# A hybrid layer on eight cores: the u projection fed by two weight loads and four x buffers, and two retention tiles moved ahead of the first step of the state recurrence

## The chip, the cores and the metric

One Trainium2 chip; all eight of its cores run the same program on different data. The metric is the device time of the slowest core, in microseconds (us).

## What is computed

One decoder layer. Each token's row x (2048 wide) is normalised and projected by w_in (2048 x 5120) into the input u of a state-space mixer (S5) and into q, k, v and g of a retention mixer; then come the output projection and a SwiGLU feed-forward network. Cut to what matters here:

```python
h = rms_norm(x, norm_mix)
proj = h @ w_in
u, q, k, v, g = jnp.split(proj, [S5_WIDTH, S5_WIDTH + RET_WIDTH, ...], axis=-1)   # 1024 columns each

# S5: 64 groups of 16 channels, each drives a complex diagonal state of 64
bu = jnp.einsum('nlgh,gph->lngp', ug.astype(jnp.complex64), b_bar)
_, xs = lax.associative_scan(_lin_combine, (a, bu), axis=0)
y = jnp.einsum('lngp,ghp->nlgh', xs, c).real + d * u
y = gelu(y) * sigmoid(gelu(y) @ w_glu + b_glu)

# retention, chunkwise: 8 heads of 128, r decays from chunk to chunk
o = (qc @ kc.T * mask) @ vc + (qc @ r) * q_decay
r_new = r * chunk_decay + (kc * k_decay).T @ vc
```

The sequence has 2048 positions and a core owns 1024 of them; states that reach into its half come from the first half, which every core therefore projects too.

## The kernel before, in words

Each core works on NT = 17 tiles of 128 tokens: tiles 0 to 7 are the half of the sequence ahead of its own, 8 to 15 its own, 16 a sample tile. The program is written by hand, one instruction stream per engine, with semaphores between them; each stream runs in the order in which it is written. Three stages matter.

**The u projection** (`turn`, `project`, the loops `for t in range(21)` and `range(22)`). SP loads tile t of x into one of two buffers `xa`. ScalarE squares it (`norm_act_head`, with the square root behind), VectorE scales it into `hb` (`norm_dve_scale`; below, a norm), TensorE transposes it (`turn`), and ScalarE evicts the transposes into a place of `ring` (`turned_out`, six tiles in two groups of three) and SP writes them to memory (hT_d). `project(g, ct)` multiplies group g of three tiles (the last, 5, has two) with block ct of 128 of the 1024 u columns, 16 matmuls. `projected(step)` says which of the eight blocks of a group stand in which step: 0 to 2, 3 to 5, then 6 and 7. TensorE does the first ahead of the step's tile and the others behind it. The u weights are four loads `wblk` of 256 columns, asked for by GpSimd, the DMA turning them from f32 into bf16. A projection's result is evicted into uT by ScalarE (even ct) or by VectorE (odd ct, a cast), a step later.

VectorE also makes the operators of the recurrence in this stage. `coefficients()` once, then eight blocks of each kind: `state_in_op` (a W block, at the steps in `W_AT`) forms products and writes them to the single buffer `Bp`, which TensorE transposes one step later, behind that step's projections, and ScalarE evicts into Wop; `state_out_op` (a C block, steps in `C_AT`) writes Cop. Ahead of writing Bp it has

```python
products(Bb, ct * 4, 8)
if ct:
    v.wait_ge(s_wt, 2 * ct)
```

that is, it waits until the previous block is transposed.

**The recurrence** has four steps `cp` of 16 state groups. TensorE forms inputs (`state_in(cp, part, x)`, with Wop), ScalarE evicts them, VectorE rotates, scans and writes the states `Xb`, and TensorE makes six output blocks (`out(cp, g)`), each with its GELU on ScalarE. TensorE fills its time between them with **the retention prefix**: 32 tiles `pre_tile(n)` (four pairs of heads, eight token tiles each), 16 matmuls of 512 columns, from `hTx` buffers read back from hT_d and weights `xw`, two halves of 8 x 512 a pair. ScalarE evicts k and v (`pre_evict`), VectorE rotates k (`pre_rotate`), and TensorE multiplies them (`pre_state(n - 1)`, behind tile n). `XFROM` says with which tile each step begins. Many of these buffers lie over others that are no longer read, and so the loads wait for counts of finished work (s_si state inputs, s_k kernels Kop, s_y output blocks, x_p prefix tiles).

**Behind it**, from about 473 us on, come glu, the retention of the core's own tiles, output projection and feed-forward network, which the diff leaves alone but for the name of one helper.

## Time and profile before

| | |
|---|---|
| timed runs | 2003.23, 2007.80, 2043.58 us; median 2007.8 |
| profiled execution | 2002.63 us, of which the span of the slowest core is 2001.1 us |
| spans of the eight cores | 1987.0 to 2001.1 us |
| TensorE, span share | 1838.6 us busy, 92% |
| VectorE | 845.2 us, 42% |
| ScalarE | 463.0 us, 23% |
| GpSimd | 291.5 us, 15% |
| software queue (weights) | 263200 packets, 111.16 MB |
| hardware queue | 44928 packets, 94.65 MB |

The shares are means over the whole span; TensorE's is near full in the feed-forward network, which has over half of the time, and far lower in the first 300 us, where the edit lies. DVE, ACT, POOL and PE in the rows below are VectorE, ScalarE, GpSimd and TensorE; L is the line in the kernel before.

### The profile page before, as it was taken

The page shows a single profiled execution, that of the slowest core. Times are in us where ns is not written, and L with a number is a line of the kernel's source. Part 1 is how long each engine was busy: PE and PEld are TensorE (multiplying, and loading weights), DVE is VectorE, ACT ScalarE, POOL GpSimd, SP SyncE. Part 2 cuts the span into 40 slices and gives each one's busy share as a digit, 9 for nine tenths or more (in the row PEclk, how much of TensorE's full clock was granted, in tenths as well). Part 3 has the DMA queues.
Part 4 walks back from the last instruction along what each step waited for, and adds up shares of the span by engine and source line. Part 5 has one row for each costly group of instructions (what it writes and reads, how often), then busy time and mean ns, then how long its engine had stood idle before and what let it go on. Part 6 is the DMA issues. An engine that isn't in the chain of part 4 may idle for free.

```text
span 2001.1 us, 32412 instructions; the slowest of 8 cores (1987.0 to 2001.1 us)
## 1 busy us (share of the span) xinstructions
PE 1838.6 (92%) x12056; PEld 1007.9 (50%) x12056; DVE 845.2 (42%) x1566; ACT 463.0 (23%) x1091; POOL 291.5 (15%) x293
## 2 busy tenths in 40 slices
PE   1899467889999999799999999999999999999997
PEld 1556333445454554345655554554555455545653
DVE  6588886883455555225251123113211311231136
ACT  3554532223344444113200000000000000000024
POOL 3001201010233322010112200220121012101100
PEclk9999678999999999899999999999999999999999
DMA  9752328794746746671749862984498278809614
GB/s 224 188 159 95 58 74 153 158 219 147 88 55 73 98 66 139 169 91 18 105 43 133 112 93 32 137 117 53 77 133 107 22 111 113 113 1 127 64 36 155
DMA packets 308282, 207.88 MB, mean 104 GB/s; under 512 B 203040, under 2 KB 279200, under 8 KB 304416
## 3 DMA queue, kind: packets, MB, share of 16 engines
q0 software_dynamic: 263200, 111.16, 46.9%
q1 hardware_dynamic: 44928, 94.65, 15.1%
q8 instruction: 99, 1.62, 0.3%
q14 instruction: 55, 0.45, 0.1%
HBM read 289.12 MB, written 27.82 MB: 158 GB/s over the span
## 4 chain that ended last, share of the span: by engine, by line
PE 58%; ACT 0%; DVE 0%; issue 0%; DVEq 0%; ACTq 0%
PE ps L1528 34%; PE ps L1553 17%; PE ps L1505 6%; PE ps L270 0%; PE ps L1541 0%; DVE yo L1584 0%; ACT sqs L1658 0%; ACT mixT L302 0%; DVE xn L1563 0%; ACT small L1665 0%; DVE small L1576 0%; DVE small L1573 0%; ACTq L1657 0%; ACTq L1661 0%; DVEq L1583 0%
## 5 line engine op out<-in xcount | busy, mean ns | idle before, releaser
L1528 PE MATMUL ps<-mixT,wgu 128*128 128x384 bf16 x4224 | 689.0, 326 | 1.5 <-ACT mixT L302 1.3
L1528 PEld LDWEIGHTS ps<-mixT,wgu 128*128 128x128 bf16 x4224 | 413.1, 98 | 275.9 <-issue 1.8
L1553 PE MATMUL ps<-w,actT 128*128 128x512 bf16 x1584 | 342.9, 379 | 0.0
L1615 DVE TENSOR_TENSOR actT<-sil,ps 128x384 bf16<-128x384 f32 x132 | 73.2, 554 | 598.2 <-ACT sil L1652 598.2
L1563 DVE TENSOR_TENSOR xn<-xn,ps 128x512 f32<-128x512 f32 x252 | 171.0, 687 | 241.8 <-PE ps L1553 158.2
L1652 ACT ACTIVATE sil<-ps 128x384 f32<-128x384 f32 x132 | 64.8, 491 | 899.4 <-PE ps L1528 899.4
L1553 PEld LDWEIGHTS ps<-w,actT 128*128 128x128 bf16 x1584 | 155.0, 98 | 186.3
L1479 POOL DMA_DIRECT2D wgu<-w_f x88 | 101.0, 1153 | 596.5 <-PE ps L1528 533.2
L417 PE MATMUL ps<-ring,wblk 128*128 128x384 bf16 (+1 forms) x768 | 128.1, 327 | 23.1 <-ACT ring L573 14.3
L1199 PE MATMUL ps<-wqg,hTo 128*128 128x512 bf16 x576 | 135.8, 379 | 0.0
L513 PE MATMUL ps<-xw,hTx 128*128 128x512 bf16 x512 | 122.0, 394 | 14.6 <-DMA xw<-w_in 10.4
L1505 PE MATMUL ps<-wo,mixT 128*128 128x512 bf16 x576 | 128.0, 384 | 1.0 <-PEq L1119 1.0
L417 PEld LDWEIGHTS ps<-ring,wblk 128*128 128x128 bf16 x768 | 75.8, 100 | 68.0 <-issue 30.7
L1505 PEld LDWEIGHTS ps<-wo,mixT 128*128 128x128 bf16 x576 | 56.6, 99 | 69.5 <-issue 4.6
L513 PEld LDWEIGHTS ps<-xw,hTx 128*128 128x128 bf16 x512 | 49.2, 101 | 76.1 <-issue 24.6
L1199 PEld LDWEIGHTS ps<-wqg,hTo 128*128 128x128 bf16 x576 | 53.3, 98 | 51.5
L1186 PE MATMUL ps<-xw,hTo 128*128 128x512 bf16 x288 | 64.9, 379 | 1.9 <-PEq L1068 1.9
L1186 PE MATMUL ps<-wkv,hTo 128*128 128x512 bf16 x288 | 65.1, 379 | 0.0
L1486 POOL DMA_DIRECT2D w<-w_f x11 | 8.2, 751 | 329.0 <-PE ps L1553 268.4
L404 PE MATMUL ps<-ident,hb 128*128 128x128 bf16 x272 | 20.4, 235 | 36.7 <-DVE hb L282 35.4
L1143 POOL TENSOR_TENSOR gs<-sg,gnw_t 128x256 f32<-128x256 f32 x36 | 30.0, 834 | 134.5 <-ACT sg L1357 134.5
L460 PE MATMUL ps<-uT,Wop 32*128 32x144 bf16 (+1 forms) x1024 | 24.5, 262 | 26.5 <-ACT wzp L608 14.6
(229 smaller groups left out, 1651.7 us busy)
## 6 DMA issues: line engine op xcount, KB each, us to landing
wgu<-w_f POOLq DMA_DIRECT2D x88, 512.0 KB, 9.0
w<-w_f POOLq DMA_DIRECT2D x11, 2048.0 KB, 17.4
xa<-xs SPq DMA_DIRECT2D x17, 1024.0 KB, 7.2
hTx<-hT_d SPq DMA_DIRECT2D x32, 512.0 KB, 5.3
xw<-w_in POOLq DMA_DIRECT2D x20, 512.0 KB, 10.6
xn<-xs SPq DMA_DIRECT2D x9, 1024.0 KB, 8.5
y<-yo SPq DMA_DIRECT2D x18, 512.0 KB, 3.4
hT_d<-ring SPq DMA_DIRECT2D x17, 512.0 KB, 6.8
```

Of the source, the lines that this page charges most:

```text
L417: ins = pe.matmul(ps[m % 4][:, 0:nt * 128], wblk[ct // 2][:, k, ct % 2 * 128:ct % 2 * 128 + 128], ring[g % 2][:, 0:nt, k, :], start=(k == ...
L513: ins = pe.matmul(ps[5 + n % 2][:], hTx[XSLOT[n]][:, k, :], xw[pi][k // 8][:, k % 8, :], start=(k == 0), stop=(k == 15))
L1143: g.tensor_tensor(out=gs[m % 2][:], in0=sg[m % 2][:], in1=gnw_t[:, hp * 256:hp * 256 + 256], op=ALU.mult).then_inc(g_gs, 1)
L1186: ins = pe.matmul(ps[n % 2][:], hTo[:, r, k, :], wkv[hp % 2][k // 8][:, k % 8, :], start=(k == 0), stop=(k == 15))
L1199: ins = pe.matmul(ps[2 + n % 2][:], hTo[:, r, k, :], wqg[hp % 2][half][:, k % 8, :], start=(k == 0), stop=(k == 15))
L1479: g.dma_start(out=wgu[fc % 3][:, :, x, :], in_=w_f1[:, c0:c0 + 128].rearrange("(k p) c -> p k c", p=128)).then_inc(s_wgu[fc % 3], 16)
L1505: ins = pe.matmul(ps[n % 4][:], mixT[:, k, ri * 128:(ri + 1) * 128], wout(hf, k, cb), start=(k == 0), stop=(k == 15))
L1528: ins = pe.matmul(ps[pb + x][:, 0:cn], wgu[fc % 3][:, k, x, :], h2T[:, k, c0:c0 + cn], start=(k == 0), stop=(k == 15))
L1553: ins = pe.matmul(ps[4 + cb][:], actT[k][:, ri * 128:(ri + 1) * 128], w2[k // 4][:, k % 4, cb * 512:(cb + 1) * 512], start=(k == 0), stop= ...
L1563: v.tensor_tensor(out=xn[:, ri, c0:c0 + 512], in0=xn[:, ri, c0:c0 + 512], in1=ps[bank][:], op=ALU.add).then_inc(s_out, 1)
L1615: v.tensor_tensor(out=actT[fi][:, c0:c0 + cn], in0=sil[n % 2][:], in1=ps[(n % 2) * 2 + 1][:, 0:cn], op=ALU.mult).then_inc(s_act, 1)
L1652: a.activation(out=sil[n % 2][:], in_=ps[(n % 2) * 2][:, 0:384], func=AF.Silu).then_inc(s_sil, 1)
```

## The change

1. The u weights come in two loads of 512 columns instead of four of 256.
2. There are four x buffers for the first eight tiles. SP asks for tiles 2 and 3 at the start; further ones only once the first weight block has landed. The state-out source `cst_t` is asked for behind them.
3. Group 0 is projected in two halves: blocks 0 to 3 in step 3, 4 to 7 in step 5. In other groups the number of projections ahead of a tile's transposes changes.
4. The W blocks stand in steps 3, 4, 5, 6, 8, 10, 12, 14 (before 2, 4, ... 16), the C blocks in 7, 9, 11, 13, 17 to 20 (before 9, 11, 13, 15, 17 to 20). Tile 0 is normed ahead of the second half of the coefficient chain, and `coefficients()` stands in step 2.
5. ScalarE evicts the previous tile's transposes ahead of the square root of the next.
6. In the recurrence tiles 0 and 1 of the prefix stand ahead of the first output block; steps hold 10, 10, 8, 2 tiles behind that, where they held 10, 10, 9, 3. Some state inputs of step 2 move behind the sixth output block of step 0. The hTx buffers are eight, in other places and another order; the second half of xw[0] no longer waits for Kop, and the halves of xw[1] change order. The two PSUM banks of the prefix are exchanged.

```diff
-        wblk = [sb("wblk%d" % i, [128, 16, 256], BF16) for i in range(4)]
+        wblk = [sb("wblk%d" % i, [128, 16, 512], BF16) for i in range(2)]
...
-        xa = [at(base + 86016 + 8192 * i, "xa%d" % i, [128, D]) for i in range(2)]
+        xa = [at(base + o, "xa%d" % i, [128, D]) for i, o in enumerate((86016, 94208, 51200, 59392))]
+        XA = [t % 4 if t < 8 else t % 2 for t in range(NT)]
+        XN = [XA[:t + 1].count(XA[t]) for t in range(NT)]
...
-            (base + 34816, mix_base + 27648), (base + 67584, base + 43008),
+            (base + 34816, mix_base + 24576), (base + 67584, base + 43008),
...
         hTx = [at(o, "hTx%d" % i, [128, 16, 128], BF16) for i, o in enumerate(
-            (base, base + 4096, base + 8704, base + 12800, mix_base + 23040, base + 43008, base + 47104))]
-        XSLOT = [4 + i % 3 if i < 6 else i % 2 if i < 16 else i % 4 for i in range(32)]
+            (base, base + 4096, base + 8704, base + 12800, mix_base + 32768, mix_base + 18432, base + 43008, base + 47104))]
+        XSLOT = [(5, 4, 6, 7, 4, 0, 1, 4, 0, 1, 4)[i] if i < 11 else (i + 1) % 2 if i < 18 else (i + 3) % 4 for i in range(32)]
+        XLAST = [max([-1] + [j for j in range(i) if XSLOT[j] == XSLOT[i]]) for i in range(32)]
...
-        XFROM = [0, 10, 20, 29, 32]
+        XFROM = [2, 12, 22, 30, 32]
+        BEHIND = [(0, 2, 4), range(6), range(6), (0, 1)]
...
         def projected(step):
 
+            if step < 6:
+                return {3: [(0, ct) for ct in range(4)], 5: [(0, ct) for ct in range(4, 8)]}.get(step, [])
             g, r = divmod(step - 3, 3)
             return [(g, ct) for ct in ((0, 1, 2), (3, 4, 5), (6, 7))[r]] if 0 <= g < 6 else []
...
-        W_AT = [2, 4, 6, 8, 10, 12, 14, 16]
-        C_AT = [9, 11, 13, 15, 17, 18, 19, 20]
+        W_AT = [3, 4, 5, 6, 8, 10, 12, 14]
+        C_AT = [7, 9, 11, 13, 17, 18, 19, 20]
...
-        def norm_act_head(a, t, x_t, hbt, n):
+        def norm_act_square(a, t, x_t, hbt, n):
             if t >= 2:
                 a.wait_ge(n["tp"], 2 * (t - 1))
             if t:
                 a.wait_ge(n["rec"], t)
             a.activation(out=hbt, in_=x_t, func=AF.Square, accum_out=small[:, 0:1]).then_inc(n["sq"], 1)
+
+        def norm_act_sqrt(a, t, n):
             a.wait_ge(n["ms"], t + 1)
             a.activation(out=small[:, 3:4], in_=small[:, 1:2], func=AF.Sqrt).then_inc(n["sqrt"], 1)
...
-                sp.dma_start(out=cst_t[:], in_=cst).then_inc(s_bc, 16)
+                sp.dma_start(out=xa[2][:], in_=xs[2]).then_inc(s_xa[2], 16)
+                sp.dma_start(out=xa[3][:], in_=xs[3]).then_inc(s_xa[3], 16)
+                sp.dma_start(out=cst_t[:], in_=cst).then_inc(s_misc, 16)
...
-                    if t + 2 < NT:
+                    if t == 0:
+                        sp.wait_ge(s_wblk[0], 16)
+                    nxt = [t + 4] if t < 4 else [8, 9][t - 4:t - 3] if t < 6 else [t + 2] if 8 <= t < NT - 2 else []
+                    for u in nxt:
                         sp.wait_ge(n1["hb"], t + 1)
-                        sp.dma_start(out=xa[t % 2][:], in_=xs[t + 2]).then_inc(s_xa[t % 2], 16)
+                        sp.dma_start(out=xa[XA[u]][:], in_=xs[u]).then_inc(s_xa[XA[u]], 16)
...
-                    if n in (1, 2):
-                        sp.wait_ge(s_si, 6 + n)
-                    elif n in (3, 4, 5):
-                        sp.wait_ge(x_p, n - 2)
-                    elif n in (6, 7):
+                    if n == 1:
+                        sp.wait_ge(s_k, 8)
+                    elif n in (2, 3):
+                        sp.wait_ge(s_si, 5 + n)
+                    elif n in (5, 6):
                         sp.wait_ge(s_y, 6)
-                    elif n in (18, 19):
+                    elif n in (19, 20):
                         sp.wait_ge(s_y, 12)
                     elif n:
-                        sp.wait_ge(x_p, n - 1 if n < 18 else n - 3)
+                        sp.wait_ge(x_p, XLAST[n] + 1)
...
-                for i in range(4):
-                    g.dma_start(out=wblk[i][:], in_=w_in[:, i * 256:(i + 1) * 256].rearrange(
+                for i in range(2):
+                    g.dma_start(out=wblk[i][:], in_=w_in[:, i * 512:(i + 1) * 512].rearrange(
...
-                g.wait_ge(s_k, 8)
                 for i in range(6):
                     g.wait_ge(s_hst[i], 16 * (3 if i < 5 else 2))
                 load_half(g, xw[0], s_kvw[1], XPAIR[0], 0, 1)
+                g.wait_ge(s_si, 8)
+                g.wait_ge(x_p, 4)
+                load_half(g, xw[1], s_kvw[0], XPAIR[1], 0, 1)
                 g.wait_ge(s_y, 6)
                 load_half(g, xw[1], s_kvw[0], XPAIR[1], 0, 0)
-                g.wait_ge(x_p, 6)
-                load_half(g, xw[1], s_kvw[0], XPAIR[1], 0, 1)
                 g.wait_ge(x_p, 8)
...
                 for t in range(21):
                     todo = projected(t)
-                    if todo:
-                        project(*todo[0])
+                    while todo and (t == 3 and len(todo) > 2 or t > 6 and t % 3 and len(todo) > 2 - (t % 3 == 2)):
+                        project(*todo.pop(0))
                     if t < NT:
                         turn(t)
-                    for g, ct in todo[1:]:
+                    for g, ct in todo:
                         project(g, ct)
...
                 state_in(1, 0, 0)
+                pre_tile(0)
                 state_in(1, 0, 1)
+                pre_tile(1)
                 state_in(1, 1, 0)
                 for cp in range(4):
                     n = XFROM[cp]
                     for g in range(6):
-                        if g == 4 and cp < 2:
-                            state_in(cp + 2, 0, 1)
-                        if g == 5 and cp < 2:
-                            state_in(cp + 2, 1, 0)
+                        if cp == 1 and g == 4:
+                            state_in(3, 0, 1)
+                        if cp == 1 and g == 5:
+                            state_in(3, 1, 0)
                         out(cp, g)
-                        if n + g < XFROM[cp + 1]:
-                            pre_tile(n + g)
+                        if g in BEHIND[cp]:
+                            pre_tile(n)
+                            n += 1
                         if g == 0 and cp < 3:
                             state_in(cp + 1, 1, 1)
                         if g == 1 and cp < 2:
                             state_in(cp + 2, 0, 0)
-                    for i in range(n + 6, XFROM[cp + 1]):
+                    if cp == 0:
+                        state_in(2, 0, 1)
+                        pre_tile(n)
+                        n += 1
+                        state_in(2, 1, 0)
+                    for i in range(n, XFROM[cp + 1]):
...
                 for t in range(22):
                     if t < NT:
-                        a.wait_ge(s_xa[t % 2], 16 * (t // 2 + 1))
-                        norm_act_head(a, t, xa[t % 2][:], hb[t % 2][:], n1)
+                        a.wait_ge(s_xa[XA[t]], 16 * XN[t])
+                        norm_act_square(a, t, xa[XA[t]][:], hb[t % 2][:], n1)
+                        if t < 3:
+                            norm_act_sqrt(a, t, n1)
                     if 0 < t <= NT:
                         turned_out(t - 1)
+                    if 3 <= t < NT:
+                        norm_act_sqrt(a, t, n1)
                     u_out(t - 1)
...
+                pre_evict(0)
                 evict(1, 0, 0)
                 evict(1, 0, 1)
+                pre_evict(1)
                 for cp in range(4):
                     n = XFROM[cp]
                     if cp < 3:
                         evict(cp + 1, 1, 0)
                     for g in range(6):
+                        if cp == 1 and g == 4:
+                            evict(3, 0, 0)
+                            evict(3, 0, 1)
                         gelu(cp, g)
-                        if n + g < XFROM[cp + 1]:
-                            pre_evict(n + g)
+                        if g in BEHIND[cp]:
+                            pre_evict(n)
+                            n += 1
                         if g == 0 and cp < 3:
                             evict(cp + 1, 1, 1)
-                        if g == 3 and cp < 2:
-                            evict(cp + 2, 0, 0)
-                            evict(cp + 2, 0, 1)
-                    for i in range(n + 6, XFROM[cp + 1]):
+                    if cp == 0:
+                        evict(2, 0, 0)
+                        evict(2, 0, 1)
+                    for i in range(n, XFROM[cp + 1]):
...
+                v.wait_ge(s_gam, 16)
+                norm_dve_scale(v, 0, xa[0][:], hb[0][:], gam[:], n1)
...
-                    if t < NT:
-                        norm_dve_scale(v, t, xa[t % 2][:], hb[t % 2][:], gam[:], n1)
-                    if t == 1:
+                    if 0 < t < NT:
+                        norm_dve_scale(v, t, xa[XA[t]][:], hb[t % 2][:], gam[:], n1)
+                    if t == 2:
                         coefficients()
...
+                    if cp == 1:
+                        n -= 2
...
-                    if cp:
-                        pre_rotate(n + 6)
+                    pre_rotate(n + 6 if cp else 2)
```

TensorE at the start, in rows of the order of its stream (hb is a normed tile to be transposed, ring times wblk a projection, Bp the transposes of a W block). Before, from the first transposes of Bp, at the end of step 3, on:

```order
L439 MATMUL ps<-ident,Bp 128x128 x16
L417 MATMUL ps<-ring_67,wblk_51 128x384 x16
L404 MATMUL ps<-ident,hb_65 128x128 x16
L417 MATMUL ps<-ring_67,wblk_52 128x384 x32
L417 MATMUL ps<-ring_67,wblk_53 128x384 x16
L404 MATMUL ps<-ident,hb_66 128x128 x16
L417 MATMUL ps<-ring_67,wblk_53 128x384 x16
L439 MATMUL ps<-ident,Bp 128x128 x16
```

and now, from the transposes of tile 3, in the middle of step 3, on:

```order
L417 MATMUL ps<-ident,hb_66 128x128 x16
L430 MATMUL ps<-ring_67,wblk_50 128x384 x32
L417 MATMUL ps<-ident,hb_65 128x128 x16
L452 MATMUL ps<-ident,Bp 128x128 x16
L417 MATMUL ps<-ident,hb_66 128x128 x16
L430 MATMUL ps<-ring_67,wblk_51 128x384 x64
L452 MATMUL ps<-ident,Bp 128x128 x16
L417 MATMUL ps<-ident,hb_65 128x128 x16
L430 MATMUL ps<-ring_68,wblk_50 128x384 x48
```

The projections of group 0 stand together in two steps, and those with the second block (wblk_51) stand ahead of the next transposes of Bp.

VectorE around its third W block (L275 or L281 begin a norm; the cast is a projection's eviction; W_tr is the count of transposed Bp halves, u_mm that of projections). Before:

```order
L817 CAST uT<-ps 128x3x8x16 [waits u_mm] x2
L275 TENSOR_SCALAR small<-small 128x1 [waits n1_sq]
L278 RECIPROCAL small<-small 128x1 [waits n1_sqrt]
L282 SCALAR_TENSOR_TENSOR hb_65<-xa_63,small,gam 128x2048 [waits n1_rec,n1_tp]
L817 CAST uT<-ps 128x3x8x16 [waits u_mm]
L775 TENSOR_TENSOR pr_58<-Bb,LPr 128x4x128 [waits ops_steps]
L776 TENSOR_TENSOR pr_59<-Bb,LPi 128x4x128
L777 TENSOR_TENSOR pr_60<-Bb,LPi 128x4x128
L778 TENSOR_TENSOR pr_61<-Bb,LPr 128x4x128
L789 TENSOR_TENSOR Bp<-pr_58,pr_59 64x4x8x16 [waits ops_steps,W_tr]
```

and now:

```order
L288 SCALAR_TENSOR_TENSOR hb_66<-xa_62,small,gam 128x2048 [waits n1_rec,n1_tp]
L807 TENSOR_TENSOR pr_56<-Bb,LPr 128x4x128 [waits ops_steps]
L808 TENSOR_TENSOR pr_57<-Bb,LPi 128x4x128
L809 TENSOR_TENSOR pr_58<-Bb,LPi 128x4x128
L810 TENSOR_TENSOR pr_59<-Bb,LPr 128x4x128
L821 TENSOR_TENSOR Bp<-pr_56,pr_57 64x4x8x16 [waits ops_steps,W_tr]
L822 TENSOR_TENSOR Bp<-pr_58,pr_59 64x4x8x16
L821 TENSOR_TENSOR Bp<-pr_56,pr_57 64x4x8x16
L822 TENSOR_TENSOR Bp<-pr_58,pr_59 64x4x8x16
L281 TENSOR_SCALAR small<-small 128x1 [waits Bp_done,n1_sq]
```

The W block stands directly behind norm five, without a norm and casts of group 0 between, and norm six behind it.

TensorE in the recurrence, from the products for Kop on (Wop are state inputs, diag, Kop and Xb an output block, xw a prefix tile, xkh its state). Before:

```order
L532 MATMUL ps<-Cop,Bq 32x256 x64
L460 MATMUL ps<-uT,Wop 128x128 x128
L460 MATMUL ps<-uT,Wop 128x144 x64
L476 MATMUL ps<-uT,diag 128x432 x2
L480 MATMUL ps<-uT,Kop 128x432
L480 MATMUL ps<-uT,Kop 128x288
L480 MATMUL ps<-uT,Kop 128x144
L486 MATMUL ps<-Xb,Cop 32x144 x24
L513 MATMUL ps<-xw_0_108,hTx_126 128x512 x8
L513 MATMUL ps<-xw_1_109,hTx_126 128x512 x8
```

and now:

```order
L545 MATMUL ps<-Cop,Bq 32x256 x64
L473 MATMUL ps<-uT,Wop 128x128 x64
L526 MATMUL ps<-xw_0_108,hTx_127 128x512 x8
L526 MATMUL ps<-xw_1_109,hTx_127 128x512 x8
L473 MATMUL ps<-uT,Wop 128x128 x64
L526 MATMUL ps<-xw_0_108,hTx_126 128x512 x8
L526 MATMUL ps<-xw_1_109,hTx_126 128x512 x8
L513 MATMUL ps<-xvh_90,xkh_88 128x128 x2
L473 MATMUL ps<-uT,Wop 128x144 x64
```

Two prefix tiles, and the state product of the first, stand between the state inputs ahead of the first output block.

## Rows read from the trace of the kernel before

**Rows 1.** Page of the kernel before: head, and the recurrence's projection line of its section 5
```profile
span 2001.1 us, 32412 instructions; the slowest of 8 cores (1987.0 to 2001.1 us)
...
L513 PE MATMUL ps<-xw,hTx 128*128 128x512 bf16 x512 | 122.0, 394 | 14.6 <-DMA xw<-w_in 10.4
```

**Rows 2.** Windows view, core 0: busy us (x instructions) of each engine, PEclk, DMA share, GB/s
```profile
125.00:150.00 25.00, 21.72 (x166) 14.07 (x165) 22.34 (x33) 14.68 (x20) 0.00 (x0) 1.00 0.50 161
...
225.00:250.00 25.00, 8.68 (x192) 5.01 (x192) 21.86 (x36) 22.07 (x63) 3.51 (x4) 0.50 0.49 64
```

**Rows 3.** Timeline of DVE, 60 to 215 us: start, us, instruction, idle before and releaser
```profile
64.25 2.35 DVE L282 SCALAR_TENSOR_TENSOR hb<-xa,small,gam 128x2048 bf16<-128x2048 f32 x1 [0.17 <-DVE small L278]
...
83.76 0.56 DVE L817 CAST uT<-ps 128x384 bf16<-128x384 f32 x1 [11.48 <-PE ps L417]
...
111.57 0.75 DVE L775 TENSOR_TENSOR pr<-cst_t,LPr 128x576 f32<-128x576 f32 x1
...
117.53 0.15 DVE L275 TENSOR_SCALAR small<-small 128x1 f32<-128x1 f32 x1 [0.17 <-DVE Cop L803]
...
120.70 0.55 DVE L817 CAST uT<-ps 128x384 bf16<-128x384 f32 x1
121.17 0.68 DVE L775 TENSOR_TENSOR pr<-Bb,LPr 128x512 f32<-128x512 f32 x1
...
123.83 0.68 DVE L789 TENSOR_TENSOR Bp<-pr,pr 64x512 bf16<-64x512 f32 x1 [0.17 <-DVE pr L778]
...
126.59 0.15 DVE L275 TENSOR_SCALAR small<-small 128x1 f32<-128x1 f32 x1 [0.17 <-DVE Bp L790]
...
156.21 2.35 DVE L282 SCALAR_TENSOR_TENSOR hb<-xa,small,gam 128x2048 bf16<-128x2048 f32 x1 [0.18 <-DVE small L278]
...
214.00 0.42 DVE L817 CAST uT<-ps 128x256 bf16<-128x256 f32 x1 [0.17 <-DVE Cop L803]
```

**Rows 4.** Timeline of DVE on core 6, the same place at the end of the projection
```profile
205.56 0.42 DVE L817 CAST uT<-ps 128x256 bf16<-128x256 f32 x1 [0.17 <-DVE Cop L803]
```

**Rows 5.** Timeline of PE, 60 to 215 us
```profile
75.39 4.77 PE L417 MATMUL ps<-ring,wblk 128*128 128x384 bf16 x16 [6.92 <-DMA wblk<-w_in]
...
110.58 2.76 PE L417 MATMUL ps<-ring,wblk 128*128 128x384 bf16 x16 [1.66 <-ACT ring L573]
113.18 1.06 PE L404 MATMUL ps<-ident,hb 128*128 128x128 bf16 x16
114.08 5.36 PE L417 MATMUL ps<-ring,wblk 128*128 128x384 bf16 x32
```

**Rows 6.** DMA view, 22 to 32 us: queue, packets, MB, share of 16 engines
```profile
q0 software_dynamic: 1807, 0.92, 75.2%
```

**Rows 7.** DMA view, 60 to 70 us
```profile
q1 hardware_dynamic: 338, 1.96, 70.6%
q0 software_dynamic: 891, 0.45, 33.9%
```

**Rows 8.** DMA view, 735 to 765 us: loads of 1024 columns
```profile
q0 software_dynamic: 2096, 4.19, 79.9%
```

**Rows 9.** DMA view, issues over the whole span: count, KB each, median us to landing
```profile
hTx<-hT_d SPq DMA_DIRECT2D x32, 512.0 KB, 5.3
xw<-w_in POOLq DMA_DIRECT2D x20, 512.0 KB, 10.6
```

**Rows 10.** Timeline of PE, 250 to 345 us
```profile
252.76 1.90 PE L460 MATMUL ps<-uT,Wop 32*128 32x128 bf16 x64 [6.71 <-ACT wzp L608]
...
266.41 0.88 PE L476 MATMUL ps<-uT,diag 128*128 128x432 bf16 x2 [8.19 <-DVE Xb L985]
...
330.96 5.85 PE L513 MATMUL ps<-xw,hTx 128*128 128x512 bf16 x16 [10.37 <-DMA xw<-w_in]
...
340.32 0.53 PE L476 MATMUL ps<-uT,diag 128*128 128x432 bf16 x2
```

**Rows 11.** Timeline of POOL, 214 to 300 us: issues of the first retention weights
```profile
233.18 1.76 POOL L217 DMA_DIRECT2D xw<-w_in  x2 [19.82 <-PE ps L460]
```

35 lines of the change are left out of this document (18 added, 17 removed).

## The prediction

> **What bounds the kernel now.** The edit lies in the first quarter of the program, so I read that part by stretches. The page's head gives the slowest core's span, 2001.1 us [rows 1]; the profiled execution took 2002.6 us, 1.5 more. Work behind this part is TensorE work issued in a fixed order, so a microsecond gained or lost here should shift it whole.
>
> Two stages matter. In the **u projection** (to 214.4 us on core 0) the windows view shows VectorE busy 22.3 us of 25 and TensorE 21.7 [rows 2]: both are near full, and VectorE is the tighter. The timeline of VectorE shows it running with gaps of 0.2 us only after 83.76, where it had stood 11.48 us for a projection [rows 3]; that projection had waited for the last u weight block, which lands at 75.4 [rows 5]. So the stage is a wait for weights, then a VectorE-bound run. In the **recurrence** VectorE sets the first step (TensorE waits 8.19 us for Xb at 266.41 [rows 10]; at 225 to 250 it is 8.7 us busy of 25, its granted clock 0.50, the lower level, 1.2 GHz [rows 2]). From there TensorE sets the pace, with one large hole, 10.37 us for the retention weights xw at 330.96 [rows 10].
>
> **Prices.** A step of VectorE's loop is one norm, some casts and at most one operator block. From the timeline [rows 3]: norm 117.53 to 120.70, 3.17 us; cast 0.47; a W block (state-in operator) 121.17 to 126.59, 5.42, of which the Bp half, from 123.83, is 2.76; a C block (state-out) 111.57 to 117.53, 5.96. TensorE [rows 5]: a projection 110.58 to 113.18, 2.60 us, and 4.77 at the lower clock after a wait; a transpose of one tile 0.90; the W transposes are the same 16 matmuls, 0.90; a projection of the last, two-tile group two thirds of 2.60, 1.75.
>
> **The two weight loads.** A packet of 512 bytes costs 0.752 x 160 / 1807 = 67 ns [rows 6], one of 2 KB 0.799 x 480 / 2096 = 183 ns [rows 8]; on the line between them 1 KB costs 106 ns. The 4 MB then take 4128 x 106 ns / 16 = 27.3 us of all engines, in place of 34.5: 7.2 less. When the second block lands depends also on the x tiles beside it (two more are asked for at the start, and four follow in a burst when the first block is in). If the loads yield to those as now, it lands 7 us earlier, at 68; if the larger packets give the queue a larger share of each engine, at 60. Between 60 and 70 us the shares were 33.9% for 891 packets beside 70.6% for 338 [rows 7]; those counts at 106 ns make 53 to 71, or 0.43 of the time where 0.32 was. I take 64: it is also when tile five can be ready (hb five began at 64.25 [rows 3] behind the same work plus a few us of waits for x).
>
> The Trainium skill has a rule on just this (DMA: Bandwidth & Descriptors, "Queues, rings and completion order"): each DMA engine takes turns between queues, a whole packet of some 9 to 17 descriptors at a time. If that number stays, doubled descriptors double what a turn moves and the block comes at 60 to 64; if a turn were filled to a fixed number of bytes, the share would not grow and it would be 68. No row here tells these two apart; the sum below does not use the rule.
>
> **The moved operator blocks.** This is where I look hardest. The new table puts W blocks 0 to 3 in steps 3 to 6 and leaves steps 15 and 16 empty. Bp is a single buffer: the Bp half of a W block waits until TensorE has transposed the previous one, and those transposes stand behind all projections of their step. In step 5 these are the four that need the second weight block. From its landing at 64:
>
> - TensorE: four projections, the first slow, 4.8 + 3 x 2.6 = 12.6, to 76.6; W transposes to 77.5.
> - VectorE has stood in W block 2 for that; Bp half 2.8 and norm six 3.2, to 83.5. TensorE idles 6 us for it.
> - Step 6: tile transposes, three projections, W transposes, 0.9 + 7.8 + 0.9, to 93.1. VectorE, done with casts and products at 87, stands 6 us again; Bp half, norm seven, to 99.1.
> - Steps 7 to 14 run on VectorE without a hole: 9 casts, 4 C, 3 W, 7 norms, 4.2 + 23.8 + 16.3 + 22.2 = 66.5. Tile fourteen is normed at 165.6. Before it was 156.21 + 2.35 = 158.6 [rows 3].
> - The tail: before, 55.8 us from there to the last cast at 214.4. Now VectorE has two blocks fewer left, but TensorE does not: casts, W block 7 and norm fifteen (9.5), its transposes, three projections, W transposes, one projection, the next transposes and two projections (0.9 + 7.8 + 0.9 + 2.6 + 0.9 + 5.2) bring the cast that stands ahead of C block 4 to +28.3. Four C blocks with their casts follow, 26. Tail 54.4: the two blocks taken out of it save 1.4, not 11.4.
>
> End of the projection: 165.6 + 54.4 = 220, against 214.4: **5.6 us later**. Bounds: with second block at 60 tile five holds it at 63, 219; at 70, 226, so +12. Downward, if the waits for transposes cost nothing, TensorE's own work from 64 on (44 projections, 11 tiles, 7 W transposes, 107.6 + 9.9 + 6.3 = 124) and a last cast end it near 194, so -20. ScalarE now evicts a tile before its next square root; that removes the waits for ring of 1.66 us and two alike [rows 5], which I count inside the sum, since VectorE sets the pace there. The first norm ahead of the coefficient chain, and that chain a step later, only shift work in a stretch that waits for weights: 0. The fourth x buffer and the gate that SP has on the first block: 0 of their own, since tile four is then ready near 53, before the projections that need it.
>
> The other cores need a word: the last cast was at 205.6 on core 6 [rows 4], since its weights came earlier. Tile five sets them now too, so they all end near 220, 14 later. They then lie level with core 0 rather than below.
>
> **The first step of the recurrence.** Two projections of the prefix (3.81 us each, 122.0 / 32 [rows 1]) move into the time before Xb. From Xb on TensorE has two fewer: -7.6 us. They are not free there. The two halves of xw are now asked for one behind the other, from 18.8 us behind the projection's end (233.18 [rows 11]); 2 MB in 4096 packets of 512 bytes at 67 ns are 17 us, so they land some 38 us behind that end, tile 0 runs at the lower clock, 6.9 us, and the state-in products that stood at 252.76 [rows 10] follow it. Tile 1 ends some 4 us behind Xb (38 + 6.9, the eviction and the state-in products of 1.9, 3 + 1.9, then 5.5 for tile 1 while the clock rises: 55.5, against Xb at 52.0), VectorE stands for it to rotate it (+3.3), and the first output block comes 7 us late. The next hT buffer lies over operators that the last state-in product reads, so its load starts only there and lands 5.3 us later [rows 9]: TensorE waits 3.5 us. Tile 5's buffer is freed by the sixth output block: 5 us more. Against that the xw hole of 10.37 us goes: half of the next weights are asked for when tile 3 is done, and one pair of loads at 10.6 [rows 9] fits behind the sixth block before tile 8 needs it. Adding these the second step begins about 123 us behind the projection's end, where it was 125.9 (340.32 - 214.4): -3. Only 20 tiles, not 22, remain: 7.6 more. Together **-10.6**. Bounds: -18 (the whole hole and both tiles), and -2 (the new waits eat all but the lower end). That the third and fourth step hold one tile less each and the second as many as before changes nothing more: from 266.41 on TensorE's largest waits are for weights and not for Xb [rows 1, 10].
>
> **Sum.** 2002.6 + 5.6 - 10.6 = 1997.6 for a profiled execution. The three timed runs and the profile lie between 2002.6 and 2007.8 but for one; the middle of those is 2 above the profile. Forecast **2000 us**, -0.4%.
>
> **Rivals.**
>
> 1. *The projection becomes TensorE's.* If Bp is handed over in time, the moved blocks fill the wait for weights and pay in full: -20 and -10.6, 1972. For it: VectorE stood 11.48 us, and rings were waited for. Against: the transposes' place behind four projections is in the order itself. Chance 0.12.
> 2. *Slower than before: the second weight block comes late.* Both halves of the u weights land together, so four projections hang on it and the two transposes waits behind them. Its price is 1:1; with 5.6 - 10.6 it decides from 69 us on. Landing at 72 with the recurrence gaining only 2: 2002.6 + 14 - 2, 2015. For it: 70.6% of the engines went to x and hT traffic at 60 to 70 us [rows 7] and there is a burst now. Chance 0.24.
> 3. *The early tiles gain nothing.* They and the two hT waits push the output blocks as far as they relieve them: 2002.6 + 5.6 - 2, 2006. Chance 0.16.
> 4. The forecast, 1990 to 2004: 0.48.
>
> **Chances.** 2% of 2007.8 is 40 us, about what a measurement of this kernel can tell from no change. Nothing above reaches a loss of 40; a gain needs rival 1 and the lower end of the recurrence together: faster 0.04, same 0.94, slower 0.02. The range leaves out half of rival 1 and the far end of rival 2: 1980 to 2016.
>
> **What would show it.** In the changed profile: TensorE's first projection with the second block near 64 us; VectorE waiting for TensorE at Bp twice, 10 us and more and then 6; tile fourteen normed near 165; the last cast near 220 and alike on all cores; Xb 52 us behind that; a wait for hT at tile 2 and tile 5; no wait of 10 us for xw; the second step's first output block 123 us behind the projection's end. Wrong it would be by the Bp waits (absent: rival 1), or by the load (rival 2).

## The result and the profile of the changed kernel

The changed kernel takes **2027.4 us** (median of 4 runs, 2022.7 to 2028.9) where the kernel before takes 2008.5 beside it (median of 4, 2003.2 to 2043.6). The ratio is **1.0105**, with a 95% interval of 1.0078 to 1.0131. The forecast was 2000 in a range of 1980 to 2016. The slowest core is now core 1. Its profile begins so:

```profile
span 2027.3 us, 32407 instructions; the slowest of 8 cores (2015.2 to 2027.3 us)
...
L526 PE MATMUL ps<-xw,hTx 128*128 128x512 bf16 x512 | 124.5, 400 | 20.0 <-DMA xw<-w_in 11.0
```

VectorE's timeline on core 1, to set against [rows 3], and the last cast of core 6, against [rows 4]:

```profile
63.82 2.35 DVE L288 SCALAR_TENSOR_TENSOR hb<-xa,small,gam 128x2048 bf16<-128x2048 f32 x1 [0.17 <-DVE small L284]
...
90.99 0.68 DVE L821 TENSOR_TENSOR Bp<-pr,pr 64x512 bf16<-64x512 f32 x1 [22.41 <-PE ps L452]
...
109.60 0.68 DVE L821 TENSOR_TENSOR Bp<-pr,pr 64x512 bf16<-64x512 f32 x1 [9.26 <-PE ps L452]
...
181.92 2.35 DVE L288 SCALAR_TENSOR_TENSOR hb<-xa,small,gam 128x2048 bf16<-128x2048 f32 x1 [0.18 <-DVE small L284]
...
214.31 0.56 DVE L851 CAST uT<-ps 128x384 bf16<-128x384 f32 x1 [5.54 <-PE ps L430]
...
240.48 0.42 DVE L851 CAST uT<-ps 128x256 bf16<-128x256 f32 x1 [0.17 <-DVE Cop L837]
```
```profile
240.71 0.42 DVE L851 CAST uT<-ps 128x256 bf16<-128x256 f32 x1 [0.17 <-DVE Cop L837]
```

VectorE stands 22.4 us ahead of the Bp half of W block 2 and 9.3 us ahead of that of W block 3, and the projection ends at 240.5. All eight cores end between 237.1 and 240.7; before they ended between 204.9 and 214.0.

TensorE on core 1 shows why, against [rows 5]:

```profile
39.26 7.86 PE L430 MATMUL ps<-ring,wblk 128*128 128x384 bf16 x32 [6.57 <-DMA wblk<-w_in]
...
66.43 1.86 PE L417 MATMUL ps<-ident,hb 128*128 128x128 bf16 x16 [6.93 <-DVE hb L288]
77.05 12.94 PE L430 MATMUL ps<-ring,wblk 128*128 128x384 bf16 x64 [8.75 <-DMA wblk<-w_in]
89.83 1.06 PE L452 MATMUL ps<-ident,Bp 128*128 128x128 bf16 x16
...
98.92 9.68 PE L430 MATMUL ps<-ring,wblk 128*128 128x384 bf16 x48
108.44 1.06 PE L452 MATMUL ps<-ident,Bp 128*128 128x128 bf16 x16
```

The second block lands at 77.05, not 64. Of these 13 us TensorE waits 8.75 for it: until 68.3 it is held by tile five, whose transposes (66.43, 1.86 us) stand ahead of the four projections. The W transposes (L452) follow these projections (x64), as worked out, and end 13.8 us behind the landing (13.5 worked out). The step after that runs partly at the lower clock: three projections take 9.7 us where 7.8 was forecast, after TensorE had stood 6.4 us for hb.

The DMA view of core 0 at 60 to 70 us answers to [rows 7]; the second fence is core 0 at 32 to 40, when the u weights have the engines almost to themselves (4 packets of the other queue):

```profile
q1 hardware_dynamic: 448, 2.53, 81.8%
q0 software_dynamic: 353, 0.35, 23.6%
```
```profile
q0 software_dynamic: 1346, 1.36, 116.3%
```

Alone, a packet of 1 KB takes 1.163 x 128 / 1346 = 111 ns, close to the 106 forecast. Beside x and hT traffic the weights' queue got **23.6%** of the engines where 33.9% was its share before: twice the size per packet did not raise its share. The other queue moved more there too, 2.53 MB where it was 1.96.

In the recurrence (core 1, against [rows 10]) the waits are those that were named:

```profile
283.51 5.18 PE L526 MATMUL ps<-xw,hTx 128*128 128x512 bf16 x16 [10.98 <-DMA xw<-w_in]
...
291.99 3.63 PE L526 MATMUL ps<-xw,hTx 128*128 128x512 bf16 x16
...
296.77 0.54 PE L489 MATMUL ps<-uT,diag 128*128 128x432 bf16 x2
...
300.90 5.02 PE L526 MATMUL ps<-xw,hTx 128*128 128x512 bf16 x16 [2.73 <-DMA hTx<-hT_d]
...
331.30 5.18 PE L526 MATMUL ps<-xw,hTx 128*128 128x512 bf16 x16 [3.83 <-DMA hTx<-hT_d]
...
366.46 0.53 PE L489 MATMUL ps<-uT,diag 128*128 128x432 bf16 x2
```

The balance between the slowest cores (core 0 before, core 1 after): last cast 214.0 to 240.5, +26.5; from there to the first product of the GLU 259.4 to 257.4, -2.0; from there to the end 1527.7 to 1529.4, +1.7. Together +26.2, the difference of the spans. Forecast were +5.6, -10.6 and 0, so of the 31.2 us that are missing in the sum the projection has 20.9, the recurrence 8.6 and the rest 1.7.

The time is that of the slowest core. To compare stages, the mean over the eight cores of the same two stretches is steadier, since the cores of one kernel differ by up to 9 us. It is used below for all kernels, in us ("end" is the last cast, "recurrence" the stretch from there to the first GLU product):

| kernel | end | recurrence | ratio to before (95%) |
|---|---|---|---|
| before | 208.1 | 258.2 | 1 |
| changed | 239.4 | 253.0 | 1.0105 (1.0078-1.0131) |
| e1, recurrence part only | 208.1 | 247.8 | 0.9942 (0.9921-0.9964) |
| e2, projection part only | 238.9 | 261.1 | 1.0142 (1.0124-1.0160) |
| e3, wide loads only | 212.3 (cores 0-3) | 258.3 | 1.0024 (1.0008-1.0039) |
| e4, transposes first | 224.0 | 252.6 | 1.0021 (1.0005-1.0037) |
| e5, four loads | 240.0 | 248.4 | 1.0091 (1.0064-1.0118) |
| e6, tile six behind block 2 | 229.0 | 249.6 | 1.0061 (1.0042-1.0080) |
| e7, no wait on block 1 | 244.2 | 250.1 | 1.0131 (1.0097-1.0166) |
| e8, old tables | 219.1 | 249.5 | 1.0002 (0.9990-1.0015) |
| e9, e6 + e8 | 213.4 | 250.1 | 0.9948 (0.9929-0.9967) |
| e10, e4 + e6 + C blocks earlier | 212.0 | 247.0 | 0.9935 (0.9917-0.9954) |
| e11, e10 with four loads | 212.4 | 247.3 | 0.9951 (0.9930-0.9972) |
| e12, before with new tables | 224.8 | 259.8 | 1.0053 (1.0036-1.0071) |
| e13, tiles 2, 3 behind block 1 | 244.4 | 252.2 | 1.0135 (1.0115-1.0155) |
| e14, e1 + tile six behind block 4 | 207.8 | 249.1 | **0.9929** (0.9917-0.9941) |
| e15, e1 + transposes first | 208.6 | 252.3 | 0.9951 (0.9938-0.9963) |
| e16, e14 + e15 | 211.3 | 246.6 | 0.9932 (0.9916-0.9948) |

In some executions the cores of one die run at a lower clock and take longer; the ratios leave such executions out, and e3's row leaves out cores 4 to 7, which ran so in its profile (before: 208.5 and 256.8 on the other four).

### The profile page after: what moved, and what is told of

It reads as the page before. It is cut to its first block, busy times and chain, and to the rows that moved or that the text cites. A ratio compares the mean times of both kernels' runs of the same rounds, so it can differ in the third digit from the quotient of the medians.

```text
span 2027.3 us, 32407 instructions; the slowest of 8 cores (2015.2 to 2027.3 us)
## 1 busy us (share of the span) xinstructions
PE 1851.4 (91%) x12056; PEld 1013.4 (50%) x12056; DVE 845.0 (42%) x1566; ACT 462.0 (23%) x1091; POOL 289.2 (14%) x291
## 4 chain that ended last, share of the span: by engine, by line
PE 58%; ACT 0%; DVE 0%; issue 0%; DVEq 0%; ACTq 0%
PE ps L1562 34%; PE ps L1587 17%; PE ps L1539 6%; PE ps L276 0%; PE ps L1575 0%; DVE yo L1618 0%; ACT sqs L1693 0%; ACT mixT L310 0%; DVE xn L1597 0%; ACT small L1700 0%; DVE small L1610 0%; DVE small L1607 0%; ACTq L1692 0%; ACTq L1696 0%; DVEq L1617 0%
## 5 line engine op out<-in xcount | busy, mean ns | idle before, releaser
L430 PE MATMUL ps<-ring,wblk 128*128 128x384 bf16 (+1 forms) x768 | 132.3, 335 | 18.0 <-DMA wblk<-w_in 15.3
L417 PEld LDWEIGHTS ps<-ident,hb 128*128 128x128 bf16 x272 | 21.1, 118 | 62.2 <-issue 61.2
## 6 DMA issues: line engine op xcount, KB each, us to landing
wgu<-w_f POOLq DMA_DIRECT2D x88, 512.0 KB, 11.7
```

The source lines that it names most:

```text
L417: ins = pe.transpose(ptb[:, kk * 128:(kk + 1) * 128], hb[t % 2][:, k * 128:(k + 1) * 128], ident[:])
L430: ins = pe.matmul(ps[m % 4][:, 0:nt * 128], wblk[ct // 4][:, k, ct % 4 * 128:ct % 4 * 128 + 128], ring[g % 2][:, 0:nt, k, :], start=(k == ...
```

## The experiments

The theory after the result is that the loss lies in the projection and has two causes: the second weight block that lands at 77, and the place of the W blocks and their transposes. The rival is that the wide loads alone do it.

**The two halves of the change (e1, e2).** The recurrence's edits (first step, slots, banks, places of the loads) on the kernel before, and the rest without them. No short diff shows this: e1 is the diff from `XSLOT`, `XFROM` and `BEHIND` on with `load_half`, `state_in`, `evict` and `pre_*`, e2 its complement.

> The kernel before with the recurrence's part of the change alone: two tiles in the first step, the new slots, banks and places of the loads; u weights, tile buffers and operator tables stay as before. Theory A (the loss lies in the u projection's part, and the recurrence's part is a gain of its own of about 5 us, the mean over five cores of the stretch from last cast to the first GLU product): last cast near 214 us, the second step's first output block near 123 us behind it, and 2003 us, 0.9975 of the kernel before. Rival B (the recurrence's part gains nothing by itself; the shorter stretch was only what a late projection end lets the weight loads catch up): ratio 0.999 to 1.002. Rival C (it reaches the 10.6 us of the forecast when the projection ends in time): 1998, 0.995.

> The changed kernel with the recurrence's part put back as before: wide u weight loads, four tile buffers, new operator tables, ScalarE's split norm, coefficients a step later. Theory A: the loss is all here, last cast near 240 us on every core as in the changed kernel, 26 us later than before, and since the old recurrence then runs unchanged behind it 2034 us, ratio 1.013. Rival B (part of the late end is absorbed by the old recurrence's 10.4 us wait for its weights, which are asked for at points that do not all move): 2024 to 2028, ratio 1.008 to 1.010, like the changed kernel itself.

Theory A for e1 gave 5 us; the recurrence gained 10.4 (258.2 to 247.8), so Rival C, the size that had been forecast, holds: 1994.0 us. That is the whole part; what the two early tiles bring without the new slots and loads was not run. e2 is Theory A's: its end is the changed kernel's, and its recurrence takes 8.1 us more than there. The 5.2 us between before and after hide 3 more: behind the new projection the *old* recurrence takes 261.1 and not 258.2, with xw waits of 12 to 16 us on all eight cores where it had 5 to 15. The cores now end together; whether their loads then meet is not tested. With the new recurrence the stretch lies between 246.6 and 253.0 in all kernels, without a clear tie to the end.

**The wide loads alone (e3).**
```
-wblk = [sb("wblk%d" % i, [128, 16, 256], BF16) for i in range(4)]
+wblk = [sb("wblk%d" % i, [128, 16, 512], BF16) for i in range(2)]
-if g == 0 and ct % 2 == 0: pe.wait_ge(s_wblk[ct // 2], 16)
+if g == 0 and ct % 4 == 0: pe.wait_ge(s_wblk[ct // 4], 16)
```

> The kernel before with one edit, the u weights in two loads of 512 columns. Theory A (the larger packets are 7 us cheaper in all, and what made the second block late in the changed kernel was the x tiles asked for together beside it): the second block lands near 68 us, VectorE's wait of 11.48 us shrinks to about 5, the last cast comes at 208 to 210 on core 0, ratio 0.997 to 0.998. Rival B (the wide loads themselves are what is late, since the queue keeps its bytes per turn and both projections halves hang on whole blocks): second block at 74 or later, last cast 214 or later, ratio 1.000 to 1.006.

Neither in full. The second block lands at 68 to 69 on cores 1 to 3, as Theory A has it; on core 0, the one that the theories name, it lands at 74 and the last cast comes at 216.3, as Rival B has it, and the ratio is Rival B's. The block is not later than the last one before (on cores 0 to 3 69.9 us on average, 71.7 before), but four projections hang on it now where two did: VectorE stands 8.7 us on core 1, and the mean end is 4 us later. Core 1, VectorE, then its DMA view from the start to the landing (68 us), then that of the kernel before on core 1 to its last landing (71 us):

```profile
75.81 0.56 DVE L817 CAST uT<-ps 128x384 bf16<-128x384 f32 x1 [8.66 <-PE ps L417]
```
```profile
q1 hardware_dynamic: 2592, 11.66, 54.4%
q0 software_dynamic: 4128, 4.19, 45.3%
```
```profile
q1 hardware_dynamic: 2594, 11.67, 53.1%
q0 software_dynamic: 8256, 4.19, 49.8%
```

With the same 11.7 MB of other traffic beside them the wide loads are about 2 us earlier, not 7. They cost 0.453 x 68 x 16 = 493 us of engine time against 0.498 x 71 x 16 = 566: 4.6 us on 16 engines instead of 7.2.

**Four loads again (e5), and the x tiles' turn (e6, e7, e13).** e5 is the changed kernel with four loads of 256 columns; the others change SyncE alone:
```
 for t in range(NT + 1):
-    if t == 0: sp.wait_ge(s_wblk[0], 16)          # e7
+    if t == 2: sp.wait_ge(s_wblk[1], 16)          # e6
+    (t == 0, behind the wait) sp.dma_start(out=xa[2]...), xa[3]   # e13, taken from the start
```

> The changed kernel with the u weights in four loads of 256 columns again, everything else as changed. Theory A (what delays the last quarter of the weights is the x and hT traffic asked for beside it; the queue's share goes by bytes, and smaller packets cost more per byte): the last block lands at 77 to 80 us, no earlier than the 76 to 77 of the wide loads, the Bp half of W block 2 still starts behind the step's four projections near 90, last cast 237 to 241, ratio 1.008 to 1.012. Rival B (the wide loads are the cause): the last block near 70 to 75 as in the kernel before, last cast 232 to 236, ratio 1.005 to 1.008.

> The changed kernel with one wait added on SyncE: x tile six and what follows it is asked for only when the second u weight block is in. Theory A (the x tiles asked for in a burst behind the first block are what moves the second block from about 69 us, where it lands in the kernel before with wide loads alone, to 76): with two or three tiles fewer beside it the block lands near 71 to 73, the Bp halves follow it one to one, last cast near 236, ratio 1.008. Rival B (the wait on the first block or the two more tiles at the start set it): second block still at 76, no change, ratio 1.0105. Rival C (tiles six and seven then come late themselves): last cast later than 241.

> The changed kernel without SyncE's wait for the first u weight block ahead of x tile four. Theory A (the bytes that have to pass before the second block is full are the same): the first block lands a few us later than 39, the second at 76 to 77 as before, last cast within 2 us of 240, ratio 1.009 to 1.012. Rival B (the wait bunches the tiles into a burst that holds up the second block): second block 3 to 6 us earlier, last cast 235 to 237, ratio 1.007 to 1.009.

> The changed kernel with x tiles two and three asked for behind the first u weight block, in front of tile four, and not at the start. Theory A (a block lands when the bytes asked for ahead of it have passed): the first block lands 5 to 8 us earlier, near 32, the second at 75 to 78 as before, since the same tiles still pass ahead of it, last cast within 2 us of 239.4 (mean of the cores), ratio 1.009 to 1.013. Rival B (the two early tiles are what delays it): second block at 68 to 72, last cast 232 to 235, ratio 1.006 to 1.008.

e5: the last block lands at 80.4 to 85.7, later than Theory A had it, and the end is the same: the wide loads are not what makes the block late. They bring it forward: on average of the cores it lands at 82.8 with four loads and at 75.4 with two, 7.4 us earlier, which is the saving that was forecast for larger packets (7.2). The comparison is not quite clean, since with four loads the first block, and with it the burst of x tiles, comes 4 us earlier. In e6 the block lands earlier than Theory A had it, at 60, and the end comes 10.4 us earlier, at 229.0 where Theory A had 236. The view of the u weight tiles on core 1 has it: the loads are issued at 4.5 and 5.8 us and land 33.6 and 54.0 us later.

```profile
L372 POOL DMA_DIRECT2D wblk<-w_in x2: 1171/1238/1304, 4.5 to 5.8; - x2
...
DMA to landing us min/median/max: 33.6/43.8/54.0
```

The block no longer holds anything up there: TensorE goes from the transposes of tile five straight into the four projections, at 67.56. The two waits of VectorE for the W transposes are still there, 11.6 and 8.3 us. TensorE, then VectorE, core 1 of e6:

```profile
65.90 1.86 PE L419 MATMUL ps<-ident,hb 128*128 128x128 bf16 x16 [6.37 <-DVE hb L288]
67.56 11.08 PE L432 MATMUL ps<-ring,wblk 128*128 128x384 bf16 x64
```
```profile
79.64 0.68 DVE L823 TENSOR_TENSOR Bp<-pr,pr 64x512 bf16<-64x512 f32 x1 [11.59 <-PE ps L454]
...
97.28 0.68 DVE L823 TENSOR_TENSOR Bp<-pr,pr 64x512 bf16<-64x512 f32 x1 [8.29 <-PE ps L454]
```

Read in the same way, e7's blocks land at 58 and 71, e13's at 32 and 63. Yet both end their projection some 5 us later than the changed kernel (their times can't be told from its time, the intervals overlap). In e7 the first block comes at 58 where it came at 39, and the projections of step 3 wait for it; in e13 x tile two lands only at 42, and ScalarE waits 17 us for it. That these two waits are the cause is read from the traces; no run takes them away. Both pairs of theories miss the end: e7's second block is 6 us earlier, as its Rival B has it, and e13's 13 us, since the late tiles put off all requests behind them, and neither end gains from it. TensorE in e7 and ScalarE in e13, both core 1:

```profile
58.13 2.08 PE L428 MATMUL ps<-ring,wblk 128*128 128x384 bf16 x6 [25.83 <-DMA wblk<-w_in]
```
```profile
41.94 1.91 ACT L302 ACTIVATE hb<-xa 128x2048 bf16<-128x2048 f32 x1 [16.99 <-DMA xa<-xs]
```

The DMA views of core 1 from the start to the second block's landing show what goes with the landing. Here is the line of the x and hT queue in e6 (to 60 us), e13 (64), e7 (71) and the changed kernel (77):

```profile
q1 hardware_dynamic: 2016, 9.04, 49.8%
```
```profile
q1 hardware_dynamic: 2321, 10.75, 52.9%
```
```profile
q1 hardware_dynamic: 2592, 12.18, 53.1%
```
```profile
q1 hardware_dynamic: 3076, 14.97, 61.1%
```

With e3 (11.66 MB, 68 us) the slope from the first to the last is (77 - 60) / (14.97 - 9.04) = 2.9 us for each megabyte of x and hT traffic that passes before the block is full. The bytes are counted up to the landing, so a late block also lets more of them pass; that fewer requests make it early is shown by e6, where one wait is all that is new. The changed kernel passes 3.3 MB more than e3, and its block lands 9 us later.

**The tables and the transposes (e4, e8, e12).** e4 is the changed kernel with the W transposes directly behind the tile's; e8 the changed kernel with the old tables; e12 the kernel before with the new ones.
```
 turn(t)
+if t - 1 in W_AT: (wait for Bp, 16 transposes)     # e4
 for g, ct in todo: project(g, ct)
-if t - 1 in W_AT: ...
```
```
-W_AT, C_AT = [3, 4, 5, 6, 8, 10, 12, 14], [7, 9, 11, 13, 17, 18, 19, 20]
+W_AT, C_AT = [2, 4, 6, 8, 10, 12, 14, 16], [9, 11, 13, 15, 17, 18, 19, 20]   # e8; e12 the reverse
```

> The changed kernel with one edit: the transposes of a W block stand directly behind the tile's transposes on TensorE and ahead of the step's projections. The second u weight block still lands near 76 us. Theory A (the order behind the four projections costs a Bp half, a norm and the second wait of 9 us): VectorE does W block 2's Bp half and norm six before the block lands, W block 3 waits for nothing, the last cast comes 12 to 16 us earlier, near 226, and the time is 2012 to 2015, ratio to the kernel before 1.002 to 1.004. Rival B (from the landing on TensorE's own work with its lower clock sets the end, and the two waits only fill time in which VectorE has nothing to gain): last cast at most 5 us earlier, ratio 1.008 to 1.011.

> The changed kernel with the operator tables of the kernel before (W blocks in steps 2, 4, 6 to 16, C blocks in 9 to 20). Theory A (besides the landing at 76, the early W blocks cost a norm and the second wait of 9 us on VectorE, and the tail gains nothing from the two empty steps): W block 2 stands in step six, VectorE norms tile six before it, W block 3 waits for nothing, last cast near 228, ratio 1.003 to 1.006. Rival B (the two blocks taken out of steps 15 and 16 do save their 11.4 us and the early ones only fill a wait): last cast 240 or later, ratio 1.0105 or more.

> The kernel before with one edit, the changed kernel's operator tables (W blocks in steps 3 to 6, 8, 10, 12, 14, C blocks in 7 to 13 and 17 to 20); four weight loads and the old recurrence stay. Theory A (W blocks in neighbouring steps wait for transposes that stand behind three projections, and in the tail TensorE takes over): VectorE waits for TensorE at the Bp halves of W blocks 2 and 3, about 8 and 9 us, the last cast comes 5 to 15 us later than the mean 208.1, ratio 1.003 to 1.007. Rival B (the tables are harmless where the last weight block holds only two projections): last cast 203 to 209, ratio 0.997 to 1.001.

All three go the way of Theory A; e4 lies inside its ranges, and e8's and e12's ends lie past them (219.1 where 228 was expected, 16.7 us where 5 to 15 were). e8 brings the end 20.3 us forward with the block landing as late as ever (TensorE resumes at 72.8 to 76.7); e12 puts it 16.7 back in the kernel before. e4 takes the two Bp waits away and gains 15.4. VectorE in e4 (core 1), where norm six now stands ahead of the cast that waits, and in e12 (core 0), where VectorE waits for the transposes at W blocks 1, 2 and 3 (9.3, 3.1 and 7.7 us; about 8 and 9 had been expected at 2 and 3):

```profile
69.93 0.68 DVE L820 TENSOR_TENSOR Bp<-pr,pr 64x512 bf16<-64x512 f32 x1 [1.57 <-PE ps L449]
...
73.59 2.35 DVE L288 SCALAR_TENSOR_TENSOR hb<-xa,small,gam 128x2048 bf16<-128x2048 f32 x1 [0.17 <-DVE small L284]
83.94 0.56 DVE L850 CAST uT<-ps 128x384 bf16<-128x384 f32 x1 [8.00 <-PE ps L430]
```
```profile
69.56 0.69 DVE L789 TENSOR_TENSOR Bp<-pr,pr 64x512 bf16<-64x512 f32 x1 [9.34 <-PE ps L439]
...
82.00 0.68 DVE L789 TENSOR_TENSOR Bp<-pr,pr 64x512 bf16<-64x512 f32 x1 [3.10 <-PE ps L439]
...
98.59 0.68 DVE L789 TENSOR_TENSOR Bp<-pr,pr 64x512 bf16<-64x512 f32 x1 [7.70 <-PE ps L439]
```

**Both causes undone, and better versions (e9 to e11, e14 to e16).** e9 is e6 and e8 together. e10 has e4's order, e6's wait and `C_AT = [7, 9, 11, 13, 16, 17, 18, 19]`; e11 the same with four loads. e14 to e16 start from e1:
```
 for t in range(NT + 1):
+    if t == 4: sp.wait_ge(s_wblk[3], 16)           # e14, e16; e15, e16: transposes as in e4
```

> The changed kernel with two edits, each of which has run alone: the operator tables of the kernel before (alone: mean last cast 219.1 us where the changed kernel has 239.4) and SyncE's wait for the second u weight block ahead of x tile six (alone: 229.0). Theory A (two separate causes that add: the tables' order costs 20 us, the late landing 10): last cast 208 to 211 on all cores, ratio to the kernel before 0.994 to 0.997. Rival B (one cause seen twice, the time in which VectorE stands still behind the late block): last cast 216 to 219, ratio 0.999 to 1.001.

> The changed kernel with its early W blocks kept and three edits: the W transposes ahead of a step's projections, x tile six asked for behind the second weight block, and the last C blocks in steps 16 to 19 where they were in 17 to 20 (VectorE waited 2.4, 5.5 and 5.5 us for TensorE in steps 15 to 17). Theory A (with the handover in time the early blocks pay, since VectorE does them while it waits for weights): last cast 203 to 208, ratio 0.990 to 0.995. Rival B (VectorE and TensorE are both full behind the landing, so that early blocks buy nothing): last cast 210 to 215, ratio 0.996 to 1.000.

> As the kernel with the three edits (early W blocks, transposes first, x tile six behind the last weight block, C blocks in 16 to 19), with the u weights in four loads of 256 columns. Theory A (two loads and four loads pass the same bytes at nearly the same time; four let two of the step's four projections go ahead before the last block): last cast 2 to 4 us earlier than with two loads, ratio 0.001 to 0.002 lower. Rival B (smaller packets cost more time on the DMA engines, last block later by 3 to 7 us): last cast 0 to 5 us later than with two loads.

> The kernel before with the recurrence's part of the change and one wait on SyncE: x tile six is asked for behind the fourth u weight block. Theory A (the last block waits for the bytes of tiles six and seven): it lands near 67 to 69 on all cores, VectorE's longest wait at the casts falls from 3 to 11 us to about 2, last cast 203 to 206 on all cores where the slowest had 213, ratio 0.990 to 0.993. Rival B (tile six itself now comes late): last cast 206 to 210, ratio 0.993 to 0.996.

> The kernel before with the recurrence's part and the W transposes ahead of a step's projections. With the old tables W blocks stand in every second step. Theory A (their transposes always had a step's time, nobody waits for them): same as without this edit, last cast mean 208, ratio 0.993 to 0.996. Rival B (projections come 0.9 us later in every second step and VectorE waits for its casts): last cast 210 to 214, ratio 0.996 to 0.998.

> The kernel before with the recurrence's part, x tile six behind the fourth weight block, and the transposes ahead of the projections. Theory A: as the kernel with the gate alone, within 1 us, ratio 0.990 to 0.993. Rival B: the two edits cost each other 3 us or more, ratio 0.995 or more.

e9 ends at 213.4, 26.0 us ahead of the changed kernel: between its two theories, with Theory A's ratio, since the wait is worth 10.4 on the new tables and 5.7 on the old. e10 reaches about the same end (212.0, Rival B's; the ratio is Theory A's) with the early W blocks; the C blocks in 16 to 19 leave VectorE waiting 3.3 and 4.3 us in the tail (core 1), so early blocks pay only once the handover is in time, and then no more than the old tables. e11 can't be told from e10. e14 lands its last block at 65 to 67 and no longer waits for it, but tile six itself now comes late (Rival B): on cores 0, 5 and 7 ScalarE waits 7.8 to 8.7 us for it, and these end at 210.8 to 212.2, the others at 204.8 to 206.8. The mean is e1's. ScalarE on core 0:

```profile
76.36 1.91 ACT L298 ACTIVATE hb<-xa 128x2048 bf16<-128x2048 f32 x1 [8.72 <-DMA xa<-xs]
```

e15 is Theory A's, and e16's ratio lies within e14's interval, though its end is 3.5 us later: on the old tables the transposes' place brings no gain in time that these runs show. The seven kernels from 0.9929 to 0.9951 can't be ranked with any certainty; **e14, 1992.1 us, beats both kernels** (0.9929), and e1 alone does nearly as well (0.9942, the intervals overlap).

## Why the prediction was wrong

**The step that failed** is "I take 64", the moment from which the four projections were counted. They began at 77.05 on the core that sets the time, outside the bounds of 60 to 70. Two things were wrong in it.

The landing of the second u weight block was the larger one. The packet's price was right (111 ns alone against 106), but the shares at 60 to 70 us were carried over as counts of packets (891 beside 338), so that larger packets would take 0.43 of the engines; they got 0.24. And the four tiles asked for in a burst were named but given no bytes: 15.0 MB of other traffic passed ahead of the block instead of 11.7. On core 1 e3, with the traffic of before, lands at 68 and the changed kernel at 77, which is 9 of the 13 us; the other 4 are the share that did not grow. The Trainium skill (DMA: Bandwidth & Descriptors, "Queues, rings and completion order") has each engine take turns between queues, a packet of some 9 to 17 descriptors at a time, from which the prediction drew 60 to 64 for a constant number of them and 68 for constant bytes. The runs are nearer to constant bytes: beside the traffic of before the wide loads land only 1.8 us earlier (e3, mean of cores 0 to 3), beside the burst 7.4 (e5 against the changed kernel), and a constant number was to bring 11 to 15.

The other thing was tile five. At 64.25 [rows 3] its norm begins; it isn't ready. Behind it come 2.35 us of norm and the tile's transposes on TensorE, so that the projections can't begin ahead of 68.3 (core 1), whenever the block lands. Of the 13 us from 64 to 77 this takes 4.3, and the row at 77.05 shows the other 8.75 as the wait for the block.

**From the landing on** the same working was 7.4 us short: 163.4 measured (240.48 - 77.05), 156 forecast. Landing to Bp half 13.9 (13.5 forecast); to the Bp half of W block 3 18.6 (15.6), where the lower clock, which I had given to the first projection alone, came back after the next wait; from there to tile fourteen 74.7 (72.5); tail 56.2 (54.4), TensorE-bound as said, VectorE waiting 2.4, 5.5 and 5.5 us for it. e6 tests the chain without the late block: tile five's norm starts at 63.3, the projections at 67.56, and core 1 ends at 227.8, where 219 was the bound for a block at 60. From 67.56 on that is 160.2 for the 156.

So a block in time would not have saved the forecast: e6 has it at 60 and takes 2018.2 us, past the end of the range, 0.6% slower than the kernel before. The new tables alone cost 16.7 to 20.3 us (e12, e8), where the whole projection was to lose 5.6. The mechanism, W transposes behind a step's projections with a single Bp, was the one written down; its size was not, and it decides more of the loss than the landing does (10.4, e6). Core 0 shows it best: TensorE resumed with its last block at 75.39 before and does so at 76.20 now, and yet the projection ends 26.3 us later (214.00, 240.28); that four projections hang on the block and not two is some 4 of these (e3). Undoing both recovers 26.0 of 31.3 us; where the other 5.3 lie the runs don't say.

**Cores.** That they all end alike was right (237.1 to 240.7), but not for the reason given. Tile five was to set them all; what they share is the second block, at 73 to 77 on every core, and the waits behind it. I set that aside as harmless; the mean end moved by 31.3 us where that of the slowest core moved by 26.5.

**The recurrence.** -10.6 was forecast. Alone it gives -10.4 (e1), on the new projection -8.1 (e2), but against the kernel before the stretch is only 5.2 us shorter in the mean and 2.0 between the slowest cores, which is what the time sees: the second miss of the sum. Step by step on core 1 of the changed kernel: xw lands 43 us behind the projection's end (38 forecast), the first output block 4.6 us behind Xb at 292.15 (7), waits for hTx of 2.7 and 3.8 us (3.5 and 5), none of 10 us for xw in the second step, whose first block stands 126.0 us behind the end (123 forecast, 125.9 on core 0 before), so that this core gains nothing up to there. Rival 3, that the early tiles gain nothing, is ruled out by e1 for the recurrence's part as a whole; on the slowest core its 2 us are what was measured.

**Rivals.** Rival 2 happened, with its mechanism, with its 2 us for the recurrence on the slowest core, and with a landing past its 72 us. At its own rate, 1:1 from 64 us on, a landing at 77 gives 2002.6 + 5.6 + 13 - 2 = 2019; of the 10 us from there to the profiled run's 2028.9 the chain's 7.4 and the 1.7 from the first GLU product on are the most. I gave it 0.24 and a range that ended below it. Rival 1 did not occur.
